# Queries and keys of the gated attention projected with features on partitions

## The edit

Tiles 24 to 31 (chunks 6 and 7) are projected by a function of their own. Blocks of 128 weight columns (one head's features) stand as weights, and all 256 tokens move, so that a tile is 24 matmuls of 256 columns, in which two heads share a PSUM bank. The copies out of PSUM stay as they were and now leave features on partitions. The 16 transposes and their semaphore go, VectorE takes the parts from SBUF, and the wait for the rotary attention's last output moves to the score products behind tile 50.

```diff
+TURNED = {AT["q_a"] // CW, AT["k_a"] // CW}
...
 # VectorE, at tiles 48 and 49
                     dve.wait_ge(S["gl_exp"], 1)
-                    dve.wait_ge(S["gl_tp"], 1)
+                    dve.wait_ge(S["evac_act"], max(TURNED) + 1)
+                    dve.wait_ge(S["evac_dve"], max(TURNED) + 1)
...
+                    queries, keys_t = (proj[:, b, AT[name]:AT[name] + CW] for name in ("q_a", "k_a"))
                     for n in (3, 0):
-                        own.step(dve.scalar_tensor_tensor(out=part(n), in0=ps[:, 4 + b, :], scalar=GDK ** -0.5,
+                        own.step(dve.scalar_tensor_tensor(out=part(n), in0=queries, scalar=GDK ** -0.5,
                                                           in1=part(n), op0=ALU.mult, op1=ALU.mult))
                     for n in (4, 1):
-                        own.step(dve.tensor_tensor(part(n), ps[:, 6 + b, :], part(n), ALU.mult))
+                        own.step(dve.tensor_tensor(part(n), keys_t, part(n), ALU.mult))
...
 # TensorE
+        def project_turned(tile, c2, q):
+            tile_ready(tile)
+            for kk in range(2):
+                k = 2 * q + kk
+                for h in range(GH):
+                    o = ps[:, 2 * c2 + h // 2, h % 2 * SEQ:(h % 2 + 1) * SEQ]
+                    cols = slice(kk * CW + h * GDK, kk * CW + (h + 1) * GDK)
+                    done = k == KC - 1 and h % 2 == 1
+                    pe.matmul(o, whi[:, tile.slot, cols], ahi[:, k, :], start=k == 0 and h % 2 == 0, stop=False)
+                    pe.matmul(o, whi[:, tile.slot, cols], alo[:, k, :], start=False, stop=False)
+                    last = pe.matmul(o, wlo[:, tile.slot, cols], ahi[:, k, :], start=False, stop=done)
+            last.then_inc(S["tiles_used"], 1)
...
-        def gla_transposes():
-            pe.wait_ge(S["mo_out"], MH)
-            for n, name in enumerate(("q_a", "k_a")):
-                for h in range(GH):
-                    for t in range(NT):
-                        col = ((h % 2) * NT + t) * P
-                        last = turn(ps[:, 4 + 2 * n + h // 2, col:col + P],
-                                    proj[:, t, AT[name] + h * GDK:AT[name] + (h + 1) * GDK])
-            last.then_inc(S["gl_tp"], 1)
...
         def gla_scores():
+            pe.wait_ge(S["mo_out"], MH)
             pe.wait_ge(S["gl_qk"], 2)
...
+            elif c in TURNED:
+                project_turned(Tile(m), c % 2, q)
             else:
                 project(Tile(m), c % 2, q)
...
-            if m == GLA_TP:
-                gla_transposes()
```

More of the change, by code:

```diff
@@ L81 @@
                   output=7, normalize=8)
-GLA_TP, GLA_QK, GLA_ACROSS, GLA_SCORES, GLA_COPIES = 47, (48, 49), 50, 51, 52
+TURNED = {AT["q_a"] // CW, AT["k_a"] // CW}
+GLA_QK, GLA_ACROSS, GLA_SCORES, GLA_COPIES = (48, 49), 50, 51, 52
 SILU, TIMES_NORM = 49, (51, 52)
@@ L320, in layer @@
              "act_split_hi act_split_lo lr_done lr_copied z_done z_read roped mo_tp mo_qk mo_s mo_max "
-             "mo_exp mo_pt mo_ptc mo_o mo_out gl_l gl_sum gl_exp gl_tp gl_qk gl_across gl_mm gl_past gl_att "
+             "mo_exp mo_pt mo_ptc mo_o mo_out gl_l gl_sum gl_exp gl_qk gl_across gl_mm gl_past gl_att "
              "gl_o gl_ssq gl_var gl_sqrt gates_f gates_p gate_a_ready y_ready y_tp ln_var "
```

## The computation

```
proj = x @ w_in                       # (256, 8192 + 16)
q_a, k_a, v_a, r_a, lr_a, q_b, k_b, v_b, gate_a, gate_b = split(proj)
g = log_sigmoid(lr_a @ w_decay + b_decay) / 16
b = cumsum of g within a chunk;  ref = b at the middle of the chunk
a = (q_a * 128**-0.5 * exp(b - ref)) @ (k_a * exp(ref - b)).T     # per head and chunk, causal
o = a @ v_a + (q_a * exp(b)) @ S;     S = exp(b_last) * S + (k_a * exp(b_last - b)).T @ v_a
y = sigmoid(gate_a) * rms_norm(o) * silu(r_a) + sigmoid(gate_b) * attention(q_b, k_b, v_b)
x = LayerNorm(2**0.25 * x + y @ w_out)
x = LayerNorm(2**0.25 * x + peer(x))  # 16384 one-neuron experts, product keys
```

## The kernel as it stood

| what | value |
|---|---|
| median of 3 runs (lowest to highest) | 1076.65 us (1074.76 to 1076.98) |
| the profiled execution | 1075.37 us, its span 1073.6 us |
| granted TensorE clock, mean | 0.998 of full speed |
| busy share: TensorE matmul, its weight loads, VectorE, ScalarE, GpSimd | 99%, 84%, 73%, 57%, 16% |
| share of TensorE in the chain that ended last | 90% |
| HBM read and written | 173 GB/s over the span |

### Profiler output for the unedited kernel

One profiled execution on the slowest core, in us unless ns is written; L12 is line 12 of the kernel. 1 busy time (PEld: TensorE's weight loads), 2 busy tenths in 40 slices (PEclk: granted clock), 3 DMA queues, 4 the chain that ended last, 5 costly groups with the idle time before them and its releaser, 6 DMA issues.

```text
span 1073.6 us, 17975 instructions
## 1 busy us (share of the span) xinstructions
PE 1059.2 (99%) x5588; PEld 904.1 (84%) x5588; DVE 785.9 (73%) x1511; ACT 610.7 (57%) x1116; POOL 173.1 (16%) x119
## 2 busy tenths in 40 slices
PE   8999999999999999999999999999999999999996
PEld 6888888878888888888889999988888888888885
DVE  4457667577999998999999888875555555555556
ACT  4347646555456666666766666665544455555443
POOL 3040002003000022233233455500000000000001
PEclk9999999999999999999999999999999999999999
DMA  7554444444455554544444444455656555555553
GB/s 282 184 194 162 139 153 155 157 138 159 157 177 193 192 180 158 165 167 157 156 160 154 139 150 142 137 175 190 202 201 207 199 195 195 193 190 191 192 192 118
DMA packets 52857, 186.48 MB, mean 174 GB/s; under 512 B 6336, under 2 KB 6976, under 8 KB 52816
## 3 DMA queue, kind: packets, MB, share of 16 engines
q1 hardware_dynamic: 51152, 181.82, 50.3%
q0 software_dynamic: 944, 3.15, 0.8%
q10 hardware_dynamic: 720, 1.05, 0.3%
HBM read 184.94 MB, written 1.05 MB: 173 GB/s over the span
## 4 chain that ended last, share of the span: by engine, by line
PE 90%; DVE 5%; DMA 2%; ACT 1%; POOL 1%; issue 1%; POOLq 0%; ACTq 0%; SPq 0%; DVEq 0%
PE ps L1505 21%; PE ps L1507 11%; PE ps L1601 11%; PE ps L1603 10%; PE ps L1602 10%; PE ps L1258 6%; PE ps L1260 5%; PE ps L1259 5%; PE ps L1556 5%; DVE wlo L791 2%; PE ps L1319 1%; DMA xraw<-xT 1%; POOL xt L423 0%; ACT whi L485 0%; DVE qs L1193 0%
## 5 line engine op out<-in xcount | busy, mean ns | idle before, releaser
L791 DVE TENSOR_TENSOR wlo<-raw,whi 128x1024 fp32r<-128x1024 f32 x341 | 423.8, 1244 | 238.4 <-ACT whi L485 235.8
L485 ACT ACTIVATE whi<-raw 128x1024 fp32r<-128x1024 f32 x343 | 363.5, 1060 | 282.5 <-DMA raw<-w_tiles_v 165.8
L1505 PE MATMUL ps<-pair,whi 128*128 128x512 f32 x1144 | 409.0, 400 | 0.0
L1507 PE MATMUL ps<-pair,wlo 128*128 128x256 f32 x1144 | 319.5, 279 | 0.0
L1505 PEld LDWEIGHTS ps<-pair,whi 128*128 128x128 f32 x1144 | 214.7, 188 | 45.9
L1507 PEld LDWEIGHTS ps<-pair,wlo 128*128 128x128 f32 x1144 | 216.0, 189 | 0.0
L1601 PE MATMUL ps<-whi,hhi 128*128 128x512 f32 x512 | 199.3, 389 | 0.5 <-DVE wlo L791 0.5
L1603 PE MATMUL ps<-whi,hlo 128*128 128x512 f32 x512 | 199.2, 389 | 0.0
L1602 PE MATMUL ps<-wlo,hhi 128*128 128x512 f32 x512 | 199.2, 389 | 0.0
L462 POOL TENSOR_TENSOR hot_j<-raw_ij,gateT 128x512 f32<-128x512 bf16 x64 | 122.0, 1907 | 329.3 <-DVE raw_ij L1163 329.3
L674 ACT ACTIVATE low<-ps 128x256 f32<-128x256 f32 x144 | 55.0, 382 | 137.8 <-PE ps L1507 136.0
(11 more groups left out here) (218 smaller groups left out, 884.8 us busy)
## 6 DMA issues: line engine op xcount, KB each, us to landing
raw<-w_tiles_u SPq DMA_DIRECT2D x128, 512.0 KB, 3.3
raw<-w_tiles_v SPq DMA_DIRECT2D x128, 512.0 KB, 3.3
raw<-w_tiles_in SPq DMA_DIRECT2D x63, 512.0 KB, 3.3
raw<-w_tiles_q SPq DMA_DIRECT2D x16, 512.0 KB, 3.2
raw<-w_tiles_out SPq DMA_DIRECT2D x8, 512.0 KB, 3.3
xt<-x POOLq DMA_DIRECT2D x1, 1024.0 KB, 6.2
raw<-w_tiles_in SPq DMA_DIRECT2D x2, 256.0 KB, 3.8
xraw<-xT SPq DMA_DIRECT2D x2, 256.0 KB, 7.8
```

Source lines behind the costliest of these rows:

```text
L485: act.activation(whi[:, tile.slot, :], raw[:, tile.slot, :], ACT.Copy)\
L791: dve.tensor_tensor(wlo[:, tile.slot, :], raw[:, tile.slot, :], whi[:, tile.slot, :].bitcast(F32), ALU.subtract)\
L1505: pe.matmul(ps[:, bank, :], whi[:, tile.slot, cols], pair[:, k, :, :].rearrange("p a n -> p (a n)"), start=k == 0, stop=False)
L1507: last = pe.matmul(ps[:, bank, SEQ:2 * SEQ], wlo[:, tile.slot, cols], ahi[:, k, :], start=False, stop=k == KC - 1)
```

## Measured

Change in run time: +0.48%.

The changed kernel takes 1082.14 us (median of 9 runs, 1080.72 to 1082.96), the kernel before 1077.05 us (9 runs, 1074.76 to 1079.05). The ratio is 1.0048, with a 95% interval of 1.0039 to 1.0057: slower by 5.1 us.

The account below looks back on a forecast made before the run. The prediction took TensorE to bound the input projection: 1.2 us more for the eight tiles less 1.75 us for the transposes gave -0.55 us. It forecast 1076.1 us, with a range of 1074.3 to 1078.2 us.

Parts of the forecast that it names:

- VectorE's products then read SBUF in place of PSUM and could start earlier, but TensorE doesn't wait for them now, so nothing is won by that.: Input projection: VectorE's products of q_a and k_a, moved to SBUF, were put at no gain, as TensorE doesn't wait for them.
- the premise that what TensorE issues is what the stage takes: Input projection, 30 to 260 us: TensorE is the bound, with three waits of 1.8 us in all, none in tiles 24 to 63.
- The sum: 1.2 us more for the eight tiles, 1.75 us less for the transposes, -0.55 us in all.: Input projection: q_a and k_a tiles go from 2.73 to 2.88 us each; 16 transposes of 109 ns behind tile 47 go.
- The rival that was named, weight loads that don't hide behind 256-column matmuls (1089 us).: Turned tiles: 188 ns loads set the pace, 4.5 us a tile, 14.3 us more in all; slower had chance 0.07.

## Looking back

### Why the prediction was wrong

**The main cause.** VectorE's products of q_a and k_a with the exponentials lost their PSUM operand. With both inputs in SBUF, the second four of them stood still while GpSimd ran its product of r_a with the norm gain at the same time: 6.8 us in place of 2.5 us. They came 3.8 us after TensorE had need of them, and in that wait TensorE's granted clock fell, so that the score products behind it (decayed queries times decayed keys) took 2.8 us more. The number that shows it: the changed kernel with nothing but GpSimd's product held back until those products were done took 1076.78 us in place of 1082.14 us, a ratio of 1.0001 (0.9991 to 1.0011) to the kernel before.

- **"VectorE's products then read SBUF in place of PSUM and could start earlier, but TensorE doesn't wait for them now, so nothing is won by that."** This is the step that failed: it put the move to SBUF at nothing. It asked only whether an earlier product could help, and not whether a slower one could hurt. With it fell the premise that what TensorE issues is what the stage takes: the changed kernel waited 3.8 us there. The slack was small: before, the products were done at 172.7 us and TensorE needed them at 174.9 us. The trace of before already had the warning: four small products with the decay to a chunk's end have both inputs in SBUF, and three of them took about 0.29 us, but the one beside GpSimd's product 2.36 us, while the products out of PSUM took 0.68 us beside it. Moving only the operands to SBUF in the kernel before, with its projection and its transposes kept, brought it to 1079.53 us, slower by 0.26% (0.16 to 0.35%).
- The Trainium skill, in "SBUF — State Buffer", section "Who interferes with whom", says that a VectorE instruction with two SBUF inputs contends with a GpSimd instruction that reads SBUF, and one with at most one SBUF input doesn't, outside VectorE's two-port modes. The traces agree: 0.68 us beside GpSimd with one input from PSUM, up to 2.9 us with both from SBUF.
- **The sum: 1.2 us more for the eight tiles, 1.75 us less for the transposes, -0.55 us in all.** Both terms held in the trace. With the eight tiles done, the changed kernel was 1.0 us behind; the tiles' matmuls of 256 columns kept the pitch of 120 ns. TensorE came to the score products 0.5 us sooner than before, counted from the same early matmuls (174.0 against 174.9 us, less the 0.4 us by which that run was ahead), close to the sum. With GpSimd's product held back the kernel ran at the time of the one before; a gain of half a microsecond is too small for these runs to show it or to rule it out.
- **The rival that was named, weight loads that don't hide behind 256-column matmuls (1089 us).** It didn't happen: the loads of the turned tiles took 191 ns from start to end, no less than the rival had them, and the pitch stayed 120 ns, so they did hide. The time came out on the other side by a way that wasn't on the list.
- **The second half of the loss, the clock.** No term of the sum had it, since no wait was foreseen. TensorE idled for 3.8 us; the granted clock, 1.00 before, was 0.84 in the mean of that idle stretch and 0.57 in the 6.5 us behind it, mostly the lower of its two levels. With the wait filled by matmuls whose results nobody reads, the clock stayed at 1.00 and the kernel took 1079.05 us in place of 1082.14, though VectorE's products came no sooner.
- The Trainium skill, in "TensorE: Matmul & The Clock Gate", section "Part 1: The HAM clock gate", says that the clock is gated to half, 1.2 GHz, when TensorE has been idle. The traces agree: 0.57 behind a wait of 3.8 us, and 0.74 behind one of 2.2 us.

### What to carry to other kernels

When a change moves an operand from PSUM to SBUF, look in the timeline for what GpSimd does at that moment: an instruction of VectorE with both inputs in SBUF took far longer there than alone: 2.9 us in place of 0.68, 2.36 in place of 0.29, up to 3.4 in place of 1.2. For each engine that feeds the bounding one, note by how much its result came early; 2.2 us of slack were enough before, and with GpSimd's product held back, the change itself left 0.5 us of them. TensorE's waits of 3.8 and 2.2 us were paid twice, as idle time and as a lower clock behind them; waits of 0.2 and 0.3 us left the clock at 1.00. What the change did to TensorE's own work was read rightly from pitches; it was the side effect on another engine that set the time.

### What the runs showed that was not expected

- The collision can be moved instead of removed: with GpSimd's product started 3.4 us later, it met two of three weight splits of VectorE, and the three took 7.87 us in place of 3.59. TensorE lost only 0.3 us, in a wait for a copy behind them; no wait for the splits themselves shows there.
- GpSimd pays as well: its two products took 4.77 us beside VectorE's products from PSUM, 5.42 us beside those from SBUF, and 6.39 us beside the splits.
- 3.8 us of matmuls whose results nobody reads made the changed kernel 2.5 to 3.1 us faster. They stood in time that was idle anyway, and kept the clock up for the work behind it.
